# Modulation vectors three to six as rows, stored to memory and fetched as broadcast rows

**Trace summary.** The page is one execution under the profiler, slowest core; times in us unless marked ns, Lnnn a source line. Parts: engine busy times, 40 slices in busy tenths (PEclk is TensorE's granted clock), DMA queues, the critical chain, the costliest instruction groups (busy, mean ns, idle before and its releaser), DMA issues.

```text
span 1344.9 us, 18074 instructions
## 1 busy us (share of the span) xinstructions
PE 1274.0 (95%) x6853; PEld 611.4 (45%) x6854; DVE 384.7 (29%) x987; ACT 187.2 (14%) x409; POOL 38.7 (3%) x44
## 2 busy tenths in 40 slices
PE   7999999999999999999999989999999998999997
PEld 5688878888653333233333223333333322333332
DVE  1499655632252211122111112111211111211112
ACT  1101114522121100011100001100110000110001
POOL 1010001210000000000000000000000000000000
PEclk9899999999999999999999999999999999999999
DMA  9898750017349999999999999699999999999995
GB/s 333 306 367 299 271 188 2 1 59 287 125 161 427 428 428 428 429 428 428 428 429 429 428 429 429 250 429 428 429 429 427 429 428 428 428 428 429 429 428 240
DMA packets 61017, 471.61 MB, mean 351 GB/s; under 512 B 4093, under 2 KB 4410, under 8 KB 36154
## 3 DMA queue, kind: packets, MB, share of 16 engines
q1 hardware_dynamic: 60160, 469.48, 84.5%
q10 hardware_dynamic: 538, 1.13, 0.2%
q0 software_dynamic: 288, 0.55, 0.2%
HBM read 470.10 MB, written 1.05 MB: 350 GB/s over the span
## 4 chain that ended last, share of the span: by engine, by line
PE 53%; DMA 42%; DVE 1%; ACT 1%; SPq 1%; issue 1%; DVEq 0%; ACTq 0%
DMA ring<-in_exp_w_dram 40%; PE bank L1359 18%; PE bank L819 12%; PE bank L1394 6%; PE bank L1255 2%; DMA ring<-in_ada_w_dram 2%; PE bank L1037 2%; PE bank L1329 2%; PE bank L1406 2%; PE bank L913 1%; PE bank L1353 1%; ACT work L674 1%; SPq L497 1%; PE bank L1173 0%; PE bank L881 0%
## 5 line engine op out<-in xcount | busy, mean ns | idle before, releaser
L1359 PE MATMUL bank<-ring,work 128*64 128x512 f32 x2112 | 470.2, 596 | 43.6 <-DMA ring<-in_exp_w_dram 43.6
L1359 PEld LDWEIGHTS bank<-ring,work 128*64 128x64 f32 x2112 | 144.6, 137 | 364.8 <-issue 277.6
L1394 PE MATMUL bank<-ring,work 128*64 128x512 f32 x1056 | 234.1, 595 | 0.9 <-ACT work L762 0.9
L1394 PEld LDWEIGHTS bank<-ring,work 128*64 128x64 f32 x1056 | 72.9, 137 | 138.0 <-issue 136.7
L769 ACT ACTIVATE work<-work 128x256 f32<-128x256 f32 x66 | 27.5, 416 | 761.0 <-DVE work L1890 761.0
L1890 DVE TENSOR_SCALAR work<-bank 128x256 f32<-128x256 f32 x66 | 27.6, 418 | 346.3 <-PE bank L1359 346.3
L819 PE MATMUL bank<-region_h,ring 128*128 128x256 f32 x576 | 126.6, 380 | 0.0
L819 PEld LDWEIGHTS bank<-region_h,ring 128*128 128x128 f32 x576 | 108.8, 190 | 14.4
L1920 DVE TENSOR_TENSOR work<-bank,work 128x512 f32<-128x512 f32 x33 | 22.8, 692 | 313.8 <-PE bank L1394 313.8
L1406 PE MATMUL bank<-work 64*128 64x512 f32 x264 | 65.6, 615 | 0.8 <-DVE work L1920 0.8
L1329 PE MATMUL bank<-qkv,work 128*64 128x512 f32 x264 | 62.3, 592 | 0.2 <-DVE work L1828 0.2
(11 more groups left out here) (307 smaller groups left out, 912.3 us busy)
## 6 DMA issues: line engine op xcount, KB each, us to landing
ring<-in_exp_w_dram SPq DMA_DIRECT2D x190, 2048.0 KB, 23.4
ring<-in_ada_w_dram SPq DMA_DIRECT2D x12, 2048.0 KB, 12.6
ring<-in_w_in_dram SPq DMA_DIRECT2D x11, 2048.0 KB, 12.7
ring<-in_w_in_dram SPq DMA_DIRECT2D x4, 1024.0 KB, 17.3
ring<-in_w_gdn_out_dram SPq DMA_DIRECT2D x2, 2048.0 KB, 11.5
ring<-in_w_out_dram SPq DMA_DIRECT2D x2, 2048.0 KB, 15.1
ring<-in_exp_w_dram SPq DMA_DIRECT2D x4, 1024.0 KB, 24.4
ring<-in_w_pool_out_dram SPq DMA_DIRECT2D x1, 2048.0 KB, 8.0
```

What stands on the lines that cost most here:

```text
L1359: mm = nc.tensor.matmul(bank[b][h * SLOTS:(h + 1) * SLOTS, :], xT[:, c % 4, c // 4, :], quads(slot_as(q, 2)[:, i, b * D:(b + 1) * D], h), ...
L1394: mm = nc.tensor.matmul(bank[2][o * SLOTS:(o + 1) * SLOTS, :], actT[:, b, c, h, :], slot_as(4 + b, 2)[:, h, lo:lo + 512], start=(b + h + c ...
```

**Old kernel.**

| what | value |
|---|---|
| time, median of 3 (lowest, highest) | 1344.75 us (1341.46, 1345.34) |
| profiled execution: its own time, its span | 1346.83 us, 1344.9 us |
| busy share of the span: PE, PEld, DVE, ACT, POOL | 95%, 45%, 29%, 14%, 3% |
| chain that ended last: PE, DMA, DVE, ACT | 53%, 42%, 1%, 1% |
| expert stage, from 390 us: PE busy, DMA share, GB/s | 900.65 of 955 us, 0.97, 410 |
| 180 to 190 us: DMA share, GB/s | 1.05, 387 |
| 190 to 200 us: DMA share, GB/s | 0.08, 28 |
| 351 to 365 and 365 to 390 us: DMA share | 0.39, 0.50 |
| granted TensorE clock from 120 us on | 1.00 |

**Computes.**

```python
c_act = jax.nn.silu(c)
mod = (c_act @ ada_w[l] + ada_b[l])[:, None, :]
sh1, sc1, gt1, sh2, sc2, gt2 = jnp.split(mod, 6, axis=-1)      # six vectors of 1024
h = rmsnorm(x, norm_mix_g[l]) * (1.0 + sc1) + sh1
x = x + gt1 * hybrid_mixer(h, ...)                             # 256 tokens, D = 1024
h = rmsnorm(x, norm_ffn_g[l]) * (1.0 + sc2) + sh2
x = x + gt2 * moe_ffn(h, router_w[l], router_b[l], ...)        # top 4 of 32 experts
return rmsnorm(x, final_norm_g)
```

**Patch.** The 128 x 512 sums of the eight chunks are now summed by TensorE to rows: a constant tile `pick` whose column 31 - n holds ones puts chunk n on partition n of `bank[7]`, with two products of 256 columns for each chunk, all in one accumulation that is opened by the first product and closed by the last. VectorE adds the bias as rows, and makes (1 + scale) times the norm's gain as rows. Eight small transposes give back the two column forms that the routing needs. GpSimd reorders two vectors, stores the rows to memory and fetches gt1 as a row broadcast to all partitions; ScalarE fetches scale and shift at the ends of the two head groups and gt2 after the tokens. The spreads by TensorE and their ScalarE copies are gone.

```diff
+        mod_rows = sb("mod_rows", [8, 512])
+        g2_rows = sb("g2_rows", [8, 512])
+        mod_dram = nc.dram_tensor("mod_rows_dram", (4, D), F32).ap()
+        dealt_dram = nc.dram_tensor("dealt_rows_dram", (2, D), F32).ap()
...
@@ gpsimd, after the eight squares of q and k
+            pool.wait_ge(vec_modrows, 2)
+            for src, row in ((mod_rows, shift_rows), (g2_rows, scale_rows)):
+                nc.gpsimd.tensor_copy(row.rearrange("r (c p) -> r p c", c=KC),
+                                      src[:, :].rearrange("r (p c) -> r p c", c=KC)).then_inc(pool_dealt, 1)
+            pool.wait_ge(pool_dealt, 2)
+            pool.dma_start(mod_dram.rearrange("a (b n) -> (a b) n", n=512), mod_rows[:, :]).then_inc(mod_stored, 16)
+            for k, row in enumerate((shift_rows, scale_rows)):
+                pool.dma_start(dealt_dram[k].rearrange("(c h p) -> h c p", c=KC, h=2),
+                               row[2 + 2 * k:4 + 2 * k, :].rearrange("r (c p) -> r c p", c=KC)).then_inc(mod_stored, 16)
+            pool.wait_ge(mod_stored, 16 * 3)
+            pool.dma_start(gt1_row, mod_dram[0].partition_broadcast(P)).then_inc(mod_stored, 16)
...
@@ scalar, at its start
+            act.dma_start(mod_rows[:, :], ada_b[0, 2 * D:6 * D].rearrange("(r n) -> r n", n=512)).then_inc(rows_in, 16)
+            for b in range(4):
+                act.dma_start(g2_rows[2 * b:2 * b + 2, :],
+                              norm_ffn_g[0].rearrange("(r n) -> r n", n=512)).then_inc(rows_in, 16)
...
@@ scalar, head groups and tail
-                if g:
-                    gt1_copy(0)
...
-                if g:
-                    gt1_copy(1)
...
+                act.wait_ge(mod_stored, 16 * 3)
+                if g:
+                    act.dma_start(shift_row, dealt_dram[0].partition_broadcast(P)).then_inc(mod_rows_in, 16)
+                else:
+                    act.dma_start(scale_row, dealt_dram[1].partition_broadcast(P)).then_inc(mod_rows_in, 16)
...
-            for i, row in enumerate((scale_row, shift_row)):
-                act.wait_ge(pe_spread, i + 4)
...
+            for h in range(2):
+                act.dma_start(gt2_row[h * SLOTS:(h + 1) * SLOTS, :],
+                              mod_dram[3, h * 512:(h + 1) * 512].partition_broadcast(SLOTS)).then_inc(mod_rows_in, 16)
...
@@ tensor
-            def ada_columns(n, out_ap):
+            def ada_sum_row(n):
 
                 pe.wait_ge(vec_ada, n + 1)
                 slot = chunk_no["ada2"][n] % RING
-                for j in range(4):
-                    mm = nc.tensor.matmul(out_ap[:, j:j + 1], ada_sum[:, n % 2, 0, j * P:(j + 1) * P],
-                                          ones[:, 0:1], start=True, stop=True)
...
+                pick = const_tile("pick")
+                for half in range(2):
+                    at = slice(half * 256, (half + 1) * 256)
+                    mm = nc.tensor.matmul(bank[7][0:32, at], pick[:, 31 - n:63 - n], ada_sum[:, n % 2, 0, at],
+                                          start=(n + half == 0), stop=(n == 7), skip_group_check=True)
+                    mm.then_inc(pe_mod if half else used[slot], 1)
...
@@ tensor, first head group, between the key products and the first growth product
+                    if t == 0 and g == 0:
+                        pe.wait_ge(vec_modrows, 2)
+                        for j in range(4):
+                            f = slice(j * P, (j + 1) * P)
+                            nc.tensor.transpose(bank[6][:, 256 + 16 * j:264 + 16 * j], mod_rows[:, f], ident[0:8, 0:8])
+                            mm = nc.tensor.transpose(bank[6][:, 264 + 16 * j:272 + 16 * j], g2_rows[:, f],
+                                                     ident[0:8, 0:8])
+                        mm.then_inc(pe_mod, 1)
...
-                if g:
-                    gt1_half(0)
...
-                if g:
-                    gt1_half(1)
...
-            spread(scale2[:, :], 0, 4)
-            spread(scale2[:, :], 1, 5).then_inc(pe_spread, 1)
...
-            spread(mod[:, 24:32], 0, 6)
-            spread(mod[:, 24:32], 1, 7).then_inc(pe_spread, 1)
-            pe.wait_ge(act_spread, 2)
...
-            for j in range(4):
-                for h in range(2):
-                    f = 4 * h + j
-                    mm = nc.tensor.matmul(bank[6][h * SLOTS:(h + 1) * SLOTS, j * P:(j + 1) * P],
-                                          mod[:, 40 + f:41 + f].to_broadcast([P, SLOTS]), ident, start=True, stop=True)
...
-            keep_warm(1, 0)
+            carry(nc.tensor.matmul(bank[0][:, 0:P], ident, ident, start=True, stop=True))
+            keep_warm(4, 0)
...
@@ vector
-            dve.wait_ge(pe_ada, 8)
-            link(tt(mod[:, 16:48], bank[7][:, 0:32], cols[:, ROW_ADA_B + 16:ROW_ADA_B + 48], ALU.add))
-            stt(scale2[:, :], mod[:, 32:40], 1.0, cols[:, ROW_G2:ROW_G2 + 8], ALU.add, ALU.mult).then_inc(vec_mod2, 1)
+            dve.wait_ge(pe_mod, 8)
+            dve.wait_ge(rows_in, 16 * 14)
+            tt(mod_rows[:, :], bank[7][0:8, :], mod_rows[:, :], ALU.add).then_inc(vec_modrows, 1)
...
+            dve.wait_ge(vec_modrows, 1)
+            stt(g2_rows[:, :], mod_rows[:, :], 1.0, g2_rows[:, :], ALU.add, ALU.mult).then_inc(vec_modrows, 1)
...
+                if g == 0:
+                    dve.wait_ge(pe_mod, 9)
+                    turned_rows = bank[6][:, 256:320].rearrange("p (j u r) -> p u r j", j=4, u=2)
+                    copy(mod[:, 24:32].rearrange("p (h j) -> p h j", h=2), turned_rows[:, 0, 2:4])
+                    copy(scale2.rearrange("p (h j) -> p h j", h=2), turned_rows[:, 1, 4:6]).then_inc(vec_mod2, 1)
...
-            dve.wait_ge(act_gt1, 2)
+            dve.wait_ge(mod_stored, 16 * 4)
...
-                dve.wait_ge(act_spread, 2)
+                dve.wait_ge(mod_rows_in, 16 * 4)
```

More of the change, by code:

```diff
@@ L180, in program @@
         ba_strips = work[:, 8960:9216]
+        shift_rows = work[0:8, 9216:9728]
+        scale_rows = work[0:8, 8192:8704]
         ada_row = [qkv[:, i:i + 2, :].rearrange("p a s -> p (a s)") for i in (20, 22)]
@@ L239, in program @@
         y_nat = take(512)
-        gt2_row = take(512)
         b2_rows = take(512)
@@ L243, in program @@
         fin_g = take(D)
+        gt2_row = take(512)
         fin = q_of.rearrange("p h s -> p (h s)").rearrange("p (t d) -> p t d", t=T)
@@ L304, in program @@
         vec_ada = sem("vec_ada")
-        pe_ada = sem("pe_ada")
+        pe_mod = sem("pe_mod")
         vec_hT = sem("vec_hT")
@@ L370, in program @@
         vec_rbias = sem("vec_rbias")
-        act_gt1 = sem("act_gt1")
-        pe_spread = sem("pe_spread")
-        act_spread = sem("act_spread")
+        vec_modrows = sem("vec_modrows")
+        pool_dealt = sem("pool_dealt")
+        mod_stored = sem("mod_stored")
+        mod_rows_in = sem("mod_rows_in")
         pe_tail = sem("pe_tail")
@@ L414, in program @@
         vec_gatew0 = sem("vec_gatew0")
-        act_gt2 = sem("act_gt2")
         vec_b2 = sem("vec_b2")
@@ L572, in _ @@
                 nc.gpsimd.tensor_tensor(o_sq[:, b, :], o_flat[:, b, :], o_flat[:, b, :], ALU.mult).then_inc(pool_osq, 1)
-            pool.wait_ge(act_spread, 4)
+            pool.wait_ge(mod_rows_in, 16 * 4)
             pool.wait_ge(vec_h2, 1)
@@ L745, in _ @@
             root(1)
-            act.wait_ge(pe_spread, 6)
-            nc.scalar.activation(gt2_row, bank[6][:, :], ACT.Copy).then_inc(act_gt2, 1)
             act.wait_ge(vec_logits, 2)
@@ L866, in _ @@
             turn_x_half(0)
-            pe.wait_ge(rows_in, 16 * 9)
+            pe.wait_ge(rows_in, 16 * 14)
             nc.tensor.transpose(bank[0][:, 0:ROWS], rows[0:ROWS, :], ident[0:ROWS, 0:ROWS])
@@ L874, in _ @@
             keep_warm(4, 3)
-            def ada_columns(n, out_ap):
+            def ada_sum_row(n):
                 pe.wait_ge(vec_ada, n + 1)
                 slot = chunk_no["ada2"][n] % RING
-                for j in range(4):
-                    mm = nc.tensor.matmul(out_ap[:, j:j + 1], ada_sum[:, n % 2, 0, j * P:(j + 1) * P],
-                                          ones[:, 0:1], start=True, stop=True)
-                    if j == 0:
-                        mm.then_inc(used[slot], 1)
-                mm.then_inc(pe_ada, 1)
+                pick = const_tile("pick")
[4 more added lines that the diff above has]
+                    mm.then_inc(pe_mod if half else used[slot], 1)
             released = {}
@@ L902, in pair_of @@
                 return mm
-            def ada2_columns(m):
-                ada_columns(m, bank[7][:, 4 * m:4 * m + 4])
             def first_pairs(i, lo):
@@ L939, in _ @@
                     free_slot(n)
+                if i == 5:
+                    pe.wait_ge(tables_in, 16)
                 if i % 2 and i > 3:
-                    ada2_columns(i // 2 - 2)
+                    ada_sum_row(i // 2 - 2)
             pe.wait_ge(early_in, 16 * 7)
-            pe.wait_ge(tables_in, 16)
             for r in range(2):
@@ L950, in _ @@
```

(46 more changed lines are left out.)

**Effect.** Run time stayed within half a per cent, up by 0.28%.

The changed kernel took 1346.76 us in the median of 20 runs (1344.69 to 1350.63), the kernel before 1342.76 us in the median of its 20 runs; the ratio is 1.0028, 95% interval 1.0021 to 1.0034, so by the ratio the change costs 3.8 us, with 2.8 to 4.6 us in the interval (the two medians differ by 4.0 us). One of the 20 runs of the kernel before took 2665.09 us, twice the others, and the ratio is of the fast runs alone, without it; the median of the other 19 is 1342.33 us. The profiled execution of the changed kernel took 1347.6 us, with a span of 1345.5 us. Its page shows PE 94% busy, PEld 45%, DVE 29%, ACT 13%, POOL 3%; the chain is 53% PE and 41% DMA.

A forecast was written before the change was run, and what follows sets the result against it. Between 50 and 390 us TensorE sets the end nearly without a gap, and changes there arrive about one to one. +0.6 +0.6 -0.3 -0.2 = +0.7 us, giving 1345.4 us, range 1341.5 to 1348.5.

The forecast's parts named there:

- The row products: In each of eight vector chunks, two products of 256 columns (0.87 us) replace 0.79 us of column products: +0.6 us.
- The eight transposes: First head group, between key products and first growth product, where TensorE idled 0.18 us: cost 0.8 us, so +0.6 us.
- gt1's spread: First half, 0.89 us directly ahead of the octet product, removed: -0.3 us; second half, in a wait that stays: nothing.
- The shift's spread: Removed spread of 1.95 us, ending 0.1 to 0.2 us after VectorE's last sum at 351.10: -0.2 us.
- The scale's spread: Removed spread lying in a wait for VectorE or ScalarE that stays: nothing gained or lost.
- The rival, stores and fetches that come too late: GpSimd's stores or the tail's fetches 6 us after need: about 1351 us; slower by over 0.3% given 0.16.

**Why the prediction was right in its verdict and short in its size.**

It said 1345.4 us, no measurable change, range 1341.5 to 1348.5. The measured 1346.76 us lies in the range and the ratio, 1.0028, within 0.3%, though the interval, 1.0021 to 1.0034, reaches past that bound. But the forecast loss was 0.7 us on a median of before of 1344.75, and against its median over more runs, 1342.76, the loss is 3.8 us (2.8 to 4.6). That the time came out within 1.4 us of the forecast was in part luck: the starting value, a median of three, was 2 us too high, and 0.7 us on top of 1342.76 would have been 1343.5. Two causes make most of the loss, and both lie in TensorE's stream, not in the stores and fetches: the row products' narrow constant lets the weight loads idle before and behind each pair, 1.43 us for the eight chunks, where the forecast had 0.6; and a removed spread (eight products that lay a vector along the free axis) had kept TensorE's clock up, 1.45 us, where the forecast had nothing.

**The row products (forecast +0.6 us).** The sums of a chunk went from four column products to a pair of row products, and this step priced the pair as two products of 256 columns inside a stream, 0.435 us each, 0.87 in all against 0.79 for four columns. With a constant as wide as its neighbours' weights the pair did take 0.86 us; with the narrow one that the kernel has, it didn't. The constant has 32 columns while the projections before and behind have 128, and the changed kernel shows the weight loads 0.33 us idle before the pair and 0.41 us idle after it: the pair took 0.98 us, and the 32 products behind it 14.01 instead of 13.92. With nothing changed but the constant, from 32 to 128 columns (and with it the output, from 32 to 128 partitions), the idle times vanished, the pair took 0.86 us and the stage from the first chunk to the first growth product lost 1.43 us (117.10 to 115.67). So rows as such cost nothing here, and the narrow weight, with its narrow output, cost 1.43 us. The Trainium skill's page "TensorEngine Tiling (Array Packing)", under "Key Properties", states that changing the tiling mode drains TensorE. The traces agree with that rule as far as they go: the profile has the narrow products as 128*32 among 128*128, the loads idle 0.33 and 0.41 us at the two changes, and with 128*128 throughout they don't; that this idle time is the drain isn't shown.

**The eight transposes (forecast +0.6 us).** They give back the column forms that the routing needs, and were priced at 0.1 us each, 0.8 in all, less 0.18 us in which TensorE had idled. With the wide constant the same stage is still 0.39 us longer than before (115.67 against 115.28), and the transposes stand in it: the first took 0.15 us, seven followed each other by about 0.06 us, not 0.1, so 0.59 us in all. This term was over-sized by 0.2 us. With the column products and one transpose of 40 columns, 0.11 us, in their place, the stage took 115.39 us.

**gt1's spread (forecast -0.3 us).** The first half of this spread, 0.89 us, stood right ahead of a product (the octet product) that also needs VectorE, and the forecast gave back 0.3 of it. From the first growth product, early in the first head group, to the output pairs the changed kernel needed 126.68 us against 126.99. Right, and for the reason given: the octet product started only 0.56 us earlier from the first growth product (60.82 us against 61.38), because it then waited for VectorE, and behind the idle time it was charged 1.13 us instead of 0.86.

**The shift's spread (forecast -0.2 us).** The forecast took this spread to end 0.1 to 0.2 us behind VectorE's last sum; by its own rows it was 0.3 (351.43 against 351.10 us). The gap between the output pairs and the mix went from 1.78 us of spread to 1.55 us of waiting, which gives the forecast 0.2, but the mix behind an idle engine is charged 0.23 us more (13.97 against 13.74). Worth nothing.

**The scale's spread (forecast: in a wait that stays, so nothing).** This is the step that failed: it took removing work from within a wait to be free. It was true that VectorE set when the output pairs could start. But the eight products of this spread had kept TensorE busy until 1.03 us before that; without them it stood idle for 2.82 us, the granted clock fell from 1.00 to 0.50 (2.4 to 1.2 GHz), and the output pairs behind ran at it for their first 3 us: 29.34 us instead of 27.89. With eight products of the identity put in the same place, and nothing else, the clock stayed at 1.00 and the pairs took 27.89 us. The stretch had no less DMA traffic then (share 1.04 and 1.11 against 0.99 and 0.99), so it wasn't contention. All three kernels that idled 2.82 us there lost the clock (pairs 29.28 to 29.58 us), and the two kernels with the eight products in its place, like the kernel before, idled 1.03 us and kept it (27.89 us). The Trainium skill's page "TensorE: Matmul & The Clock Gate", under "Part 1: The HAM clock gate", states two levels, 1.2 and 2.4 GHz, of which the lower is the one of an idle engine; the trace agrees (granted clock 1.00 before the 2.82 us of idle time, 0.50 behind it).

**The rival, stores and fetches that come too late.** It didn't happen. GpSimd's stores were in by 186.2 us, and it then stood idle for 12.2 us before its first product. A kernel with all the stores and fetches, the column products and the busy-keeping products took 311.23 us from the first chunk to the first gather, against 311.26 in the kernel before.

**The sum.** Between the first chunk and the first gather of the experts the changed kernel needs 314.21 us against 311.26: +2.95 us, which is +1.82 (narrow rows 1.43, transposes and what is left 0.39), -0.31 (gt1) and +1.44 (clock). The expert stage is the same, 954.05 against 954.16 us, so the loss arrives at the end whole, as forecast. The 2.95 us lie inside the measured interval. The rest to its middle, about 0.9 us, stays open: it may be noise, or lie ahead of the first chunk, which the seven profiles reach anywhere from 75.5 to 80.0 us, for the most part by how often the clock falls, and where the changed kernel issues five more small loads on ScalarE. That part wasn't isolated. Two kernels that are the same ahead of the first chunk had medians of 11 runs 2 us further apart than their stages allow, so 0.9 us can be scatter. Nor do the kernels' times by themselves separate the two causes, as their intervals overlap; the stages do, since in two profiles of the kernel before the three up to the experts repeat to 0.02 us.

**What to carry to other kernels.**

Work of TensorE that lies in a wait isn't free to remove: look at how long the engine is idle once it is gone, and if that grows as here, from 1.03 to 2.82 us, try products without a use in its place (eight of them gave back 1.45 us in the stage behind). When a small product stands within a stream of large ones, give its weights as many columns as its neighbours have, even if most are zeros: four times the columns made these eight pairs, with what follows them, cheaper by 1.43 us. Before comparing two profiles, compare each with its kernel's median, and compare by stage, not by span.

**What the runs showed of the hardware that was not expected.**

- Four times wider weights made a pair of products shorter, 0.86 us against 0.98, and the 32 behind it too, 13.81 against 14.01.
- Idle times of 1.03 and 1.55 us ahead of the next products left the granted clock at 1.00; with one of 2.82 us it went to 0.50, in all three kernels that had it. In the changed kernel it fell while TensorE was idle and was back about 3 us after work began; in the kernel with the wide constant it was still at 1.00 in the first 0.8 us of work (320 to 321 us), then low until between 324 and 325 us, and the loss was a little greater (pairs 29.58 against 29.34 us).
- The start of the kernel has a visible source of scatter: a fall of the clock to 0.50 at 52 to 54 us, in three of seven profiles, lengthens the 32 products that it meets by 1.69 us (15.74 against 14.05), and one near 42 us, in five of seven, lengthens eight products by about 1.4 us or a little more (3.3 to 3.6 against 1.92). That these falls make the spread of the times without a profile, 1341.4 to 1345.4 us in 19 runs of the kernel before, fits in size but isn't shown, and what decides whether they happen was not found.
